# A hybrid decoder step on eight cores: two engines take out the block-inverse lifts, key units stand between them, and the page softmax and V pages move two scan steps ahead

## The chip, the cores and the metric

The kernel runs on one Trainium2 chip, the same program on all 8 cores, each with its own prompt and its own decode rows. A core has a matmul engine (TensorE, PE in the profile), a vector engine (VectorE, DVE), a scalar engine (ScalarE, ACT) and GpSimd (POOL); SyncE (SP) issues DMAs, and GpSimd issues the indirect ones (gathers). Each engine works through its own instructions in order; semaphores join them. The metric is the device time of the slowest core, in microseconds (us).

## The reference, cut to what matters

One layer with two branches on the same projections: differential attention (A) and a gated delta net (B). It is run for a prompt (1024 tokens) and for 8 decode rows that read 32 cached pages each.

```python
proj = h @ w_in      # aq ak av az | bq bk bv bz | bb ba ga gb
# branch B, prompt: chunks of 64, amat = I + strict lower part
sol = lax.linalg.triangular_solve(amat, rhs, left_side=True, lower=True, unit_diagonal=True)
u, w = sol[..., :dv], sol[..., dv:]
def step(s, xs):                      # lax.scan over the chunks
    v_new = u_c - einsum('nhcd,nhde->nhce', w_c, s)
    o = einsum(qg_c, s) + einsum(qk_c, v_new)
    s = s * gl_c + einsum('nhcd,nhce->nhde', kg_c, v_new)
# branch A, decode rows: softmax over cached pages and the own key
k_all = concatenate([past_k, ak]); v_all = concatenate([past_v, av])
o_a = _diff_attend(aq, k_all, v_all, pos, k_pos, lam)
y = sigmoid(ga) * (o_a @ w_up_a) + sigmoid(gb) * (o_b @ w_up_b)
```

## The kernel before, in words

The kernel uses chunks of 128 tokens. The projections run in fp32 as **split products**: weights and tokens are split into a high and a low part, and three 128x512 matmuls (line L1453: high by high, high by low, low by high) make one unit. Eight units (one for each 128 rows of the weights) make a tile. ScalarE makes the high part (`weights_hi`, L643), GpSimd the low part (`weights_lo`, L383), SyncE loads the raw weights into a ring of six. The decode rows ride along: `sample_unit` (L1446) multiplies the raw weights by the sample column, one unit beside each split unit.

The middle of the program, on which the change works, has these parts in this order.

1. **Inverse and scores.** The 32 unit-triangular matrices (8 chunks, 4 heads) are inverted as 32x32 diagonal blocks by substitution on VectorE: `invert(j)` for j = 0 to 30 (L1159, L1160). Between them VectorE reduces the products of the sampled queries with K pages: `scores(g)`, L1106, one call for each gather of two pages. GpSimd multiplies pages 4 to 11 (L553) and needs the reduction of an earlier one before it may write its products again. Pages 12 to 15 are both multiplied and reduced on VectorE. `SCORE_STEPS` says before which `invert(j)` a score stands. After the loop come the remaining scores of GpSimd's pages, then the chunk product `QK` (L1193), a small step (L1196), then `scores(12)` to `scores(15)`.
2. **Value tiles.** Meanwhile TensorE makes the value tiles (AV). It computes running sums (L1505) once VectorE has done `QK`, then the last units of tile 6 and tile 7, with six sample units of AK riding beside tile 7.
3. **The return of the inverse.** SyncE stores the diagonal inverses to DRAM once they are done, waits for the store and for `scores(12)` (whose buffer it reuses), and loads them as `Xc`. VectorE transposes them (L1207).
4. **Lifts.** The 32x32 inverses are lifted to 64 and then to 128 in four stages, each for two groups G of 16 matrices: 32x32 matmuls L1663 and L1664 (stage 0), L1666 to L1668 (stage 1), 64x64 matmuls L1670 (stage 2) and L1672 (stage 3). ScalarE takes each result out of PSUM (`lift`, L773 to L785) and copies the diagonal blocks (`yd_done`, L814). After both groups of a stage TensorE does two units of key tile 0.
5. **Scan.** Eight steps t. Each has `scan_r` (L1713), `scan_w` (L1721) and `scan_s` (L1728) on TensorE, between them the nine matmul groups of the next key tile, and VectorE answers each (L1238, L1243, L1250). The page softmax of the decode rows (maximum `mx1`, its transposes and products through TensorE, `scx`, the exponential on ScalarE) stands in steps 1 and 2, the sum `prs` in step 3. V pages are gathered by GpSimd (L532, a ring of two buffers) and multiplied by TensorE (L1741, `decode_next`) three groups per step from step 3, 16 groups in all: 3 each in steps 3 to 7, the last one behind the loop. After the scan come the outputs of the last chunk (L1802, L1827) and the gates and output projections.

The own key is the decode rows' key of the new token (`own_key`, `own_key_score`).

## Time and profile before

| what | value |
|---|---|
| median of 3 runs | 494.53 us (492.88 to 497.94) |
| the profiled execution | 493.74 us |
| its longest span, core 0 | 492.2 us |
| spans of the eight cores | 482.0 to 492.2 us |
| TensorE busy, core 0 | 446.6 us, 91% |
| VectorE, ScalarE, GpSimd busy | 57%, 33%, 30% |
| lift stage, first lift to first scan product, core 0 | 246.64 to 280.35 us |
| scan, to the last chunk's outputs, core 0 | 280.35 to 380.8 us |

The span runs from the first to the last instruction of a core; the device time has 1.5 us around it. A row of a timeline gives start, duration, line, operation, and in brackets the idle time of the engine just before it with what ended that idle time. In rows of stretches PEclk is the clock granted to TensorE as a share of 2.4 GHz.

### The profile page before, as it was taken

What the parts mean: (1) busy time and instruction counts of PE and PEld (TensorE: products, weight loads), DVE (VectorE), ACT (ScalarE), POOL (GpSimd) and SP (SyncE); (2) the same over time, 40 slices, a digit from 0 to 9 for tenths busy, and PEclk for the clock granted to TensorE, in tenths of its full rate; (3) what the DMA queues carried; (4) which work ended last, traced back from release to release, by engine and by line L of the source; (5) the groups of instructions that cost most, each with busy time, mean ns of one, the idle gap of its engine ahead of it and who ended that gap; (6) DMA issues with size and microseconds to landing.
All of it is one profiled execution on the core that took longest, in us unless ns stands there. A gap on an engine that the chain in (4) does not pass through costs nothing.

```text
span 492.2 us, 9753 instructions; the slowest of 8 cores (482.0 to 492.2 us)
## 1 busy us (share of the span) xinstructions
PE 446.6 (91%) x3595; PEld 317.5 (65%) x3595; DVE 282.9 (57%) x542; ACT 162.5 (33%) x327; POOL 148.6 (30%) x110
## 2 busy tenths in 40 slices
PE   1999899979899977996989999999967999999997
PEld 1777674658788646884669888887635455554453
DVE  2793478606889988885620188555611676741210
ACT  3860263247532342431382313222202234422010
POOL 0000000376576398847521221443520110010000
PEclk9999999989999997997985699999988999999999
DMA  7872006681015143416731300344694999912001
GB/s 174 275 217 64 25 0 168 176 235 33 15 31 161 44 104 112 128 49 211 170 88 44 108 0 1 95 154 140 129 310 186 263 323 257 353 48 67 2 2 44
DMA packets 30703, 61.61 MB, mean 125 GB/s; under 512 B 11448, under 2 KB 11840, under 8 KB 30656
## 3 DMA queue, kind: packets, MB, share of 16 engines
q1 hardware_dynamic: 26048, 44.20, 31.3%
q0 software_dynamic: 4608, 16.78, 11.1%
q8 instruction: 30, 0.49, 0.4%
q14 instruction: 17, 0.14, 0.1%
HBM read 58.31 MB, written 2.67 MB: 124 GB/s over the span
## 4 chain that ended last, share of the span: by engine, by line
PE 65%; DVE 17%; DMA 6%; issue 6%; ACT 3%; POOL 2%; DVEq 1%; SPq 0%; ACTq 0%; POOLq 0%
PE ps L1453 24%; PE ps L1759 7%; PE ps L1446 5%; DVE big L950 4%; DMA pages<-in_cache_v,ridx 4%; PE ps L1943 3%; PE ps L1922 3%; DVE kwork L1160 2%; DVE ps L1159 2%; DVE sc L1106 2%; PE ps L1604 2%; PE ps L1476 2%; PE ps L1741 2%; PE ps L1589 2%; PE ps L1860 2%
## 5 line engine op out<-in xcount | busy, mean ns | idle before, releaser
L519 POOL TENSOR_TENSOR sm<-sm,half 128x8 f32<-128x8 f32 (+3 forms) x18 | 23.3, 1297 | 161.3 <-DVE sm L968 62.9
L1453 PE MATMUL ps<-whi,xhi 128*128 128x512 f32 x128 | 58.5, 457 | 3.7 <-POOL wlo L383 3.7
L1453 PE MATMUL ps<-xhi,whi 128*128 128x512 f32 x128 | 54.3, 424 | 6.1 <-DVE wlo L383 6.1
L1453 PE MATMUL ps<-wlo,xhi 128*128 128x512 f32 x128 | 53.5, 418 | 0.0
L1453 PE MATMUL ps<-whi,xlo 128*128 128x512 f32 x128 | 53.3, 416 | 0.0
L1453 PE MATMUL ps<-xlo,whi 128*128 128x512 f32 x128 | 51.5, 402 | 0.0
L1453 PE MATMUL ps<-xhi,wlo 128*128 128x512 f32 x128 | 51.4, 402 | 0.0
L383 POOL TENSOR_TENSOR wlo<-wraw,whi 128x512 fp32r<-128x512 f32 x24 | 35.9, 1524 | 25.3 <-ACT whi L643 25.2
L950 DVE SCALAR_TENSOR_TENSOR big<-vmem,cst,big 128x1024 f32<-128x1024 f32 x24 | 38.0, 1583 | 2.8 <-ACT utail L666 0.6
L1453 PEld LDWEIGHTS ps<-whi,xhi 128*128 128x128 f32 x128 | 26.0, 203 | 14.7 <-issue 10.4
L1453 PEld LDWEIGHTS ps<-xhi,whi 128*128 128x128 f32 x128 | 25.0, 195 | 13.7 <-issue 9.3
L532 POOL DMA_INDIRECT pages<-in_cache_v,ridx x16 | 16.5, 1029 | 51.7 <-PE ps L1741 33.8
L1759 PE MATMUL ps<-wmem,xmem 128*128 128x512 f32 x64 | 30.8, 623 | 0.0
L1453 PEld LDWEIGHTS ps<-wlo,xhi 128*128 128x128 f32 x128 | 26.0, 203 | 6.3
L1453 PEld LDWEIGHTS ps<-whi,xlo 128*128 128x128 f32 x128 | 26.4, 206 | 4.1
L1453 PEld LDWEIGHTS ps<-xlo,whi 128*128 128x128 f32 x128 | 24.9, 194 | 5.7
L1446 PE MATMUL ps<-wraw,xcol 128*1 128x128 f32 x512 | 23.0, 271 | 6.0 <-DMA wraw<-in_w_chunks 5.2
L1453 PEld LDWEIGHTS ps<-xhi,wlo 128*128 128x128 f32 x128 | 25.0, 195 | 4.4
L1446 PEld LDWEIGHTS ps<-wraw,xcol 128*1 128x1 f32 x512 | 8.5, 81 | 25.9 <-issue 24.6
L967 DVE TENSOR_REDUCE sm<-kwork 128x8 f32<-128x512 f32 x9 | 6.1, 682 | 29.0 <-ACT kwork L837 28.9
L553 POOL TENSOR_TENSOR prod<-pages,qB 128x1024 f32<-128x1024 f32 x8 | 20.5, 2558 | 6.2 <-DVE sc L1106 6.1
L1759 PEld LDWEIGHTS ps<-wmem,xmem 128*128 128x128 f32 x64 | 12.0, 198 | 14.3 <-issue 14.3
(372 smaller groups left out, 865.7 us busy)
## 6 DMA issues: line engine op xcount, KB each, us to landing
wraw<-in_w_chunks SPq DMA_DIRECT2D x48, 256.0 KB, 3.8
wmem<-in_w_chunks SPq DMA_DIRECT2D x16, 512.0 KB, 11.2
big<-in_xT SPq DMA_DIRECT2D x8, 512.0 KB, 9.8
wraw<-in_w_chunks SPq DMA_DIRECT2D x8, 512.0 KB, 7.6
big<-in_w_out SPq DMA_DIRECT2D x8, 512.0 KB, 8.2
big<-in_w_up_b SPq DMA_DIRECT2D x4, 512.0 KB, 11.3
xmem<-in_w_up_a SPq DMA_DIRECT2D x4, 512.0 KB, 11.9
ld_dram<-big SPq DMA_DIRECT2D x32, 16.0 KB
```

The source lines that it names most:

```text
L383: ops.tensor_tensor(wlo[:, k, :], raw(n, k), whi[:, k, :].bitcast(F32), ALU.subtract).then_inc(s[lo_signal(n)[0]], 1)
L519: return nc.gpsimd.tensor_tensor(dst, src, n, ALU.pow).then_inc(signalled(signal), 1)
L532: nc.gpsimd.indirect_dma_start(page_buffer(g) if name == "cache_k" else pages[:, slot, :], None, a[name], bass.IndirectOffsetOnAxis(ap=rid ...
L553: nc.gpsimd.tensor_tensor(products(g).rearrange("p (a n) -> p a n", a=TPR), pages[:, g % PAGE_RING, :].rearrange("p (a n) -> p a n", a=TPR ...
L950: ins = V.scalar_tensor_tensor(yv, ub[:, f % 2, tap:tap + SEQ], convw[:, AH + f, tap:tap + 1], yv, ALU.mult, ALU.add)
L1106: V.tensor_reduce(sc[:, TPR * g:TPR * g + TPR, :].rearrange("p a e -> p (a e)"), products(g).rearrange("p (e d) -> p e d", d=DH), AX_X, AL ...
L1159: link(V.tensor_tensor(o3, bc(BP[:, j, j + 1:32], m), XB3[:, j, 0:m].unsqueeze(1).to_broadcast([P, n, m]), ALU.mult))
L1446: ins = T.matmul(ps[32 * g:32 * g + 1, 7, 0:HD], xcol[:, k:k + 1], raw(n, k)[:, g * HD:(g + 1) * HD], start=(k == 0), stop=(k == KD - 1), ...
L1453: ins = T.matmul(dst, left[u], right[v], start=first and i == 0, stop=last and i == 2, **more)
L1759: ins = T.matmul(bank(n % 2), xown[:, k, :], raw(n, k), start=(k == 0), stop=(k == KD - 1))
L1922: ins = T.matmul(bank((2, 0)[m] + i), src[:, k, :], w[:, k, i, :], start=(k == 0), stop=(k == AH - 1))
L1943: ins = T.matmul(bank(i), yT[:, k * P:(k + 1) * P], wout[:, k, i * W:(i + 1) * W], start=(k == 0), stop=(k == KD - 1))
```

## The change

- **Lifts.** `lift(stage)` on ScalarE takes out group 0 alone, a new one on VectorE group 1; the semaphore `lift_evac` becomes `lift_act` and `lift_dve`. TensorE does one key unit after each of the eight lifts, and each lift waits for its own group's engine. The diagonal copies are split between the two engines.
- **Sample key.** Norm, rotation and score of the own key stand between the lifts on VectorE, ahead of the scan.
- **Page softmax.** Its steps stand in scan step 0 (the exponential too), the sum `prs` in step 1.
- **V pages.** Gathers and products start in step 1. The second gather waits for `yd_done` and ScalarE's last lift.
- **Inverse and scores.** The convolution of the last feature stands ahead of `invert(0)` to `invert(3)`; seven of GpSimd's pages are scored inside the loop, one after it.
- **Weights.** ScalarE's splitting of AV and AK waits for the landing of the raw weights and for TensorE's last use of the old high part, and not for the sample unit; the sample units of AV and AK stand as two in the tile before, at k = 3, and four after it.

```diff
@@ -47,7 +47,7 @@
-SCORE_STEPS = (8, 12, 16, 20, 24, 28)
+SCORE_STEPS = (8, 11, 14, 17, 20, 24, 28)
@@ -398,7 +406,7 @@
-                    if n < BV:
+                    if n != BV:
@@ -588,9 +597,12 @@
-        gather("cache_v", 1, "lift_mm", 8)
+        po.wait_ge(*once("skmean_ready"))
+        power(sgr, sgq, half[:, 0:2], "skrs_ready")
+        po.wait_ge(*once("yd_done"))
+        gather("cache_v", 1, "lift_act", 4)
         def key_scale(t):
@@ -598,15 +610,13 @@
-        po.wait_ge(*once("skmean_ready"))
-        power(sgr, sgq, half[:, 0:2], "skrs_ready")
             if t == OWN:
-            for part in range(3 if t >= 3 else 0):
+            for part in range(3 if t >= 1 else 0):
@@ -639,7 +649,11 @@
         def weights_hi(n, k0, k1):
-                act.wait_ge(s["raw_used"], n * KD + k + 1)
+                if n == BV:
+                    act.wait_ge(s["raw_used"], n * KD + k + 1)
+                else:
+                    weights_landed(act, n, k)
+                    act.wait_ge(*(whi_freed(n, k) if k < OWN else (s["f_ready"], 2 * AH) if n == AV else (s["vt_ready"], NT)))
@@ -761,29 +774,24 @@
-        def lift(stage, G):
-            e, b0 = slice(16 * G, 16 * G + 16), LIFT_BANK[G]
-            act.wait_ge(s["lift_mm"], 2 * stage + G + 1)
-            def blocks(b, rows, n):
-                return ps[rows, b0 + b, :].rearrange("p (e n) -> p e n", n=n)
+        def lift(stage):
+            act.wait_ge(s["lift_mm"], 2 * stage + 1)
-                nc.scalar.activation(t1s[G][32:64], blocks(0, slice(32, 64), 32), ACT.Copy)
-                ins = nc.scalar.activation(t1s[G][96:P], blocks(1, slice(96, P), 32), ACT.Copy)
+                nc.scalar.activation(t1s[0][32:64], lifted(0, 0, slice(32, 64), 32), ACT.Copy)
+                ins = nc.scalar.activation(t1s[0][96:P], lifted(0, 1, slice(96, P), 32), ACT.Copy)
-                nc.scalar.activation(Xf[G][32:64, :, 0:32], blocks(0, slice(32, 64), 32), ACT.Copy, scale=-1.0)
-                nc.scalar.activation(LTe[0:32, e, 32:64], blocks(0, slice(0, 32), 32), ACT.Copy, scale=-1.0)
-                ins = nc.scalar.activation(LTe[64:96, e, 96:P], blocks(1, slice(64, 96), 32), ACT.Copy, scale=-1.0)
+                nc.scalar.activation(Xf[0][32:64, :, 0:32], lifted(0, 0, slice(32, 64), 32), ACT.Copy, scale=-1.0)
+                nc.scalar.activation(LTe[0:32, 0:16, 32:64], lifted(0, 0, slice(0, 32), 32), ACT.Copy, scale=-1.0)
+                ins = nc.scalar.activation(LTe[64:96, 0:16, 96:P], lifted(0, 1, slice(64, 96), 32), ACT.Copy, scale=-1.0)
-                    ins = nc.scalar.activation(Xf[G][64:P, 8 * i:8 * i + 8], blocks(i, slice(64, P), 64), ACT.Copy)
+                    ins = nc.scalar.activation(Xf[0][64:P, 8 * i:8 * i + 8], lifted(0, i, slice(64, P), 64), ACT.Copy)
-                    ins = nc.scalar.activation(LTe[0:64, 16 * G + 8 * i:16 * G + 8 * i + 8, 64:P], blocks(i, slice(0, 64), 64), ACT.Copy, scale=-1.0)
-            ins.then_inc(s["lift_evac"], 1)
+                    ins = nc.scalar.activation(LTe[0:64, 8 * i:8 * i + 8, 64:P], lifted(0, i, slice(0, 64), 64), ACT.Copy, scale=-1.0)
+            ins.then_inc(s["lift_act"], 1)
@@ -807,20 +815,16 @@
-        for G in range(2):
-            lift(0, G)
-        for b in range(4):
+        lift(0)
+        weights_hi(AK, RIDING, RIDING + 1)
+        lift(1)
+        weights_hi(AK, RIDING + 1, KD)
+        sample_row(AK)
+        lift(2)
+        for b in range(2):
-            ins = nc.scalar.activation(LTe[r, :, r], Yc[r], ACT.Copy)
-        ins.then_inc(once("yd_done")[0], 1)
-        weights_hi(AK, RIDING, RIDING + 1)
-        for G in range(2):
-            lift(1, G)
-        weights_hi(AK, RIDING + 1, KD)
-        for stage in range(2, 4):
-            for G in range(2):
-                lift(stage, G)
-        sample_row(AK)
+            nc.scalar.activation(LTe[r, :, r], Yc[r], ACT.Copy)
+        lift(3)
         def keys_T(t):
@@ -848,7 +852,7 @@
-            if t == 2:
+            if t == 0:
@@ -1164,18 +1168,16 @@
+        evac(6)
-        evac(6)
+        conv_taps(6)
-        invert(0)
-        conv_taps(6)
-        invert(1)
+        conv_silu(6)
-        conv_silu(6)
-        invert(2)
+        for j in range(4):
+            invert(j)
-        invert(3)
@@ -1186,8 +1188,7 @@
-        for g in range(SCORED + len(SCORE_STEPS), LATE):
-            scores(g)
+        scores(LATE - 1)
@@ -1207,13 +1208,43 @@
-        dve.wait_ge(*once("qg_done"))
-        for G in range(2):
+        def keep_inverse(G):
-            ins = V.tensor_copy(Xf[G][32:64, :, 32:64], Xc[32:64, e])
-        ins.then_inc(once("xf_done")[0], 1)
+            return V.tensor_copy(Xf[G][32:64, :, 32:64], Xc[32:64, e])
+        def lift(stage):
+            e = slice(16, 32)
+            dve.wait_ge(s["lift_mm"], 2 * stage + 2)
+            if stage == 0:
+                V.tensor_copy(t1s[1][32:64], lifted(1, 0, slice(32, 64), 32))
+                ins = V.tensor_copy(t1s[1][96:P], lifted(1, 1, slice(96, P), 32))
+            elif stage == 1:
+                V.tensor_scalar(Xf[1][32:64, :, 0:32], lifted(1, 0, slice(32, 64), 32), -1.0, None, ALU.mult)
+                V.tensor_scalar(LTe[0:32, e, 32:64], lifted(1, 0, slice(0, 32), 32), -1.0, None, ALU.mult)
+                ins = V.tensor_scalar(LTe[64:96, e, 96:P], lifted(1, 1, slice(64, 96), 32), -1.0, None, ALU.mult)
+            elif stage == 2:
+                for i in range(2):
+                    ins = V.tensor_copy(Xf[1][64:P, 8 * i:8 * i + 8], lifted(1, i, slice(64, P), 64))
+            else:
+                for i in range(2):
+                    ins = V.tensor_scalar(LTe[0:64, 16 + 8 * i:24 + 8 * i, 64:P], lifted(1, i, slice(0, 64), 64), -1.0, None, ALU.mult)
+            ins.then_inc(s["lift_dve"], 1)
+        dve.wait_ge(*once("qg_done"))
+        keep_inverse(0).then_inc(once("xf_done")[0], 1)
+        lift(0)
+        keep_inverse(1)
+        lift(1)
+        for b in range(2, 4):
+            r = slice(32 * b, 32 * b + 32)
+            ins = V.tensor_copy(LTe[r, :, r], Yc[r])
+        ins.then_inc(once("yd_done")[0], 1)
+        sample_norm(AK, "skmean_ready")
+        lift(2)
         def own_key():
@@ -1250,17 +1281,19 @@
+        own_key()
+        lift(3)
+        own_key_score()
-        dve.wait_ge(s["lift_evac"], 8)
+        dve.wait_ge(s["lift_act"], 4)
+        dve.wait_ge(s["lift_dve"], 4)
-            if t == 0:
-                sample_norm(AK, "skmean_ready")
-            if t == 2:
+            if t == 0:
@@ -1269,17 +1302,13 @@
             if t == OWN - 1:
-            if t == 2:
+            if t == 0:
-            if t == 0:
-                own_key()
             if t == 1:
-                own_key_score()
-            if t == 3:
@@ -1467,8 +1500,11 @@
-                if last and k < RIDING and n + 1 < AZ:
-                    sample_unit(n + 1, k)
+                if last and n == AV:
+                    if k < OWN:
+                        ins.then_inc(s["whi_free"], 1)
+                    if k == 3:
+                        sample_units(AK, 0, 2)
         def transposes(dst, src, n=AH):
@@ -1653,7 +1692,7 @@
-                pe.wait_ge(s["lift_evac"], 2 * stage + G - 1)
+                pe.wait_ge(s[("lift_act", "lift_dve")[G]], stage)
@@ -1707,7 +1747,8 @@
         def scan_r(c):
-            pe.wait_ge(s["lift_evac"], 8)
+            pe.wait_ge(s["lift_act"], 4)
+            pe.wait_ge(s["lift_dve"], 4)
@@ -1744,7 +1785,7 @@
         def decode_next(t, part):
-            g = 3 * (t - 3) + part
+            g = 3 * (t - 1) + part
@@ -1770,10 +1811,9 @@
-        for stage in range(4):
-            for G in range(2):
-                lift(stage, G)
-            key_tile(0, 2 * stage, 2 * stage + 2)
+        for i in range(KD):
+            lift(i // 2, i % 2)
+            key_tile(0, i, i + 1)
@@ -1784,14 +1824,14 @@
-            if t == 2:
+            if t == 0:
-            if t == 2:
+            if t == 0:
```

The order of instructions changes at three places of the middle part. The names: `prod` and `t2s` hold group 0's and group 1's products of the lifts, `big` the lifted matrices, `kwork` the diagonal inverses, `pages` their transposes.

First, TensorE, stages 2 and 3 of the lifts. Before:

```order
L1670 MATMUL ps<-prod,big 64x64 [waits lift_evac]
L1670 MATMUL ps<-prod,big 64x64 x15
L1670 MATMUL ps<-t2s,big 64x64 [waits lift_evac]
L1670 MATMUL ps<-t2s,big 64x64 x15
L1453 MATMUL ps<-whi,xhi 128x512 [waits wlo_pool]
L1453 MATMUL ps<-whi,xlo 128x512
L1453 MATMUL ps<-wlo,xhi 128x512
L1453 MATMUL ps<-whi,xhi 128x512 [waits wlo_pool]
...
L1672 MATMUL ps<-big,prod 64x64 [waits lift_evac,act_once]
```

Now:

```order
L1709 MATMUL ps<-prod,big 64x64 [waits lift_act]
L1709 MATMUL ps<-prod,big 64x64 x15
L1486 MATMUL ps<-whi,xhi 128x512 [waits wlo_pool]
L1486 MATMUL ps<-whi,xlo 128x512
L1486 MATMUL ps<-wlo,xhi 128x512
L1709 MATMUL ps<-t2s,big 64x64 [waits lift_dve]
L1709 MATMUL ps<-t2s,big 64x64 x15
L1486 MATMUL ps<-whi,xhi 128x512 [waits wlo_pool]
...
L1711 MATMUL ps<-big,prod 64x64 [waits lift_act,dve_once]
```

Two key units in a row have become one after each group of 16 or 32 lifting matmuls.

Second, VectorE between the last lifts and the first scan step. Before:

```order
L1214 COPY t2s<-kwork 32x16x32
L1215 COPY t2s<-kwork 32x16x32
L967 TENSOR_REDUCE sm<-kwork 128x8 [waits k_evac]
L968 TENSOR_SCALAR sm<-sm 128x8 [waits v_]
L1238 SCALAR_TENSOR_TENSOR t2s<-ps,egn,big 128x128 [waits lift_evac,r_ready]
```

Now, from the third stage on:

```order
L1231 COPY t2s<-ps 64x512 [waits lift_mm]
...
L995 TENSOR_TENSOR srow<-srow,sm 128x128 [waits pool_once]
...
L1234 TENSOR_SCALAR big<-ps 64x8x64 [waits lift_mm]
...
L1257 TENSOR_TENSOR srot<-srow 128x128 [waits dve_once]
...
L1262 TENSOR_TENSOR sc<-sc,cst 128x8 [waits v_,page_red]
L1263 TENSOR_REDUCE sm<-sc 128x8 [waits v_]
L971 TENSOR_REDUCE sm<-kwork 128x8 [waits k_evac]
L972 TENSOR_SCALAR sm<-sm 128x8 [waits v_]
L1269 SCALAR_TENSOR_TENSOR t2s<-ps,egn,big 128x128 [waits lift_act,lift_dve,r_ready]
```

VectorE's evacuations (L1231, L1234) and the own key (L995 to L1263) have come ahead of the first answer of the scan (L1269, which was L1238).

Third, TensorE in the first scan step. Before, with nothing of the pages in it:

```order
L1713 MATMUL ps<-qB,big 128x128 [waits lift_evac,s_done]
...
L1721 MATMUL ps<-t2s,big 128x128 [waits r_done]
...
L1728 MATMUL ps<-t2s,big 128x128 [waits ws_done,k2t_evac]
...
L1453 MATMUL ps<-whi,xhi 128x512 [waits k_evac]
```

Now:

```order
L1754 MATMUL ps<-qB,big 128x128 [waits lift_act,lift_dve,s_done]
...
L1829 MATMUL ps<-early,sm 8x128 [waits dve_once]
L1762 MATMUL ps<-t2s,big 128x128 [waits r_done]
...
L1769 MATMUL ps<-t2s,big 128x128 [waits ws_done,k2t_evac]
...
L1836 MATMUL ps<-sm,ones 128x8 [waits dve_once]
L1486 MATMUL ps<-whi,xhi 128x512 [waits k_evac]
```

The transpose L1829 and the product L1836 of the page softmax, which stood in the third step, now stand in the first.

## Rows read from the trace of the kernel before

**Rows 1.** Two of the cores: span and mean granted clock.
```profile
core 0: 492.2 us, clock 0.950
core 1: 486.4 us, clock 0.968
```

**Rows 2.** Waits of TensorE, core 0, from 170 to 395 us.
```profile
engine line waited for: us in total, times, longest us
PE ps L1741 <- DMA pages<-in_cache_v,ridx: 6.2, 2, 3.8
PE ps L1505 <- DVE sm L1196: 4.9, 1, 4.9
```

**Rows 3.** Timeline of GpSimd at 216 us: start, duration, instruction, idle before.
```profile
216.19 2.39 POOL L553 TENSOR_TENSOR prod<-pages,qB 128x1024 f32<-128x1024 f32 x1 [6.13 <-DVE sc L1106]
```

**Rows 4.** Timeline of VectorE, core 0, from 224 to 245 us.
```profile
224.12 1.22 DVE L1106 TENSOR_REDUCE sc<-prod 128x16 f32<-128x1024 f32 x1 [1.79 <-POOL prod L553]
228.24 1.22 DVE L1106 TENSOR_REDUCE sc<-prod 128x16 f32<-128x1024 f32 x1 [2.90 <-POOL prod L553]
...
231.80 1.22 DVE L1106 TENSOR_REDUCE sc<-kwork 128x16 f32<-128x1024 f32 x1
...
244.35 1.25 DVE L1207 STREAM_TRANSPOSE pages<-kwork 128x1024 f32<-128x1024 f32 x1 [3.43 <-DMA kwork<-xd_dram]
```

**Rows 5.** Stretches of core 0: busy time, granted clock, share of DMA.
```profile
core 0: us, PE busy (x) PEld busy (x) DVE busy (x) ACT busy (x) POOL busy (x), PEclk, DMA share, GB/s
228.40:235.20 6.80, 4.56 (x15) 4.01 (x16) 6.59 (x10) 0.60 (x1) 2.90 (x2) 0.50 0.45 130
246.60:255.70 9.10, 7.72 (x346) 6.17 (x346) 3.05 (x7) 8.28 (x11) 1.55 (x2) 1.00 0.43 114
255.70:279.60 23.90, 23.90 (x151) 20.63 (x151) 0.86 (x2) 9.57 (x18) 4.26 (x4) 0.50 0.23 71
280.35:374.80 94.45, 88.01 (x751) 68.60 (x750) 55.12 (x140) 18.84 (x31) 30.46 (x24) 0.98 0.43 130
374.80:380.80 6.00, 4.94 (x40) 4.00 (x38) 2.05 (x9) 2.54 (x12) 0.00 (x0) 0.72 0.08 29
380.80:492.20 111.40, 105.17 (x890) 56.73 (x890) 49.61 (x78) 25.82 (x58) 6.06 (x6) 1.00 0.49 151
```

**Rows 6.** The same for stretches of the lift stage of core 1.
```profile
257.00:259.10 2.10, 0.00 (x0) 0.01 (x1) 0.00 (x0) 2.03 (x5) 1.26 (x1) 1.00 0.00 0
259.10:264.40 5.30, 5.28 (x64) 5.30 (x64) 0.00 (x0) 3.37 (x6) 1.26 (x1) 0.67 0.12 21
264.40:267.50 3.10, 3.10 (x10) 1.94 (x9) 0.00 (x0) 1.08 (x2) 0.00 (x0) 0.50 0.38 139
267.50:271.30 3.80, 3.80 (x64) 3.80 (x64) 0.00 (x0) 1.07 (x2) 0.00 (x0) 0.97 0.00 0
```

**Rows 7.** Timeline of ScalarE: one evacuation of a lift.
```profile
248.55 0.59 ACT L774 ACTIVATE kwork<-ps 32x512 f32<-32x512 f32 x1
```

**Rows 8.** Timeline of VectorE: a tile read from PSUM.
```profile
284.75 0.69 DVE L1243 TENSOR_TENSOR t2s<-ps,s2e 128x512 f32<-128x512 f32 x1
```

**Rows 9.** Timeline of TensorE: the first product of scan steps 1, 2, 3, 6 and 7.
```profile
289.26 0.50 PE L1713 MATMUL ps<-qB,big 128*128 128x128 f32 x3
...
298.33 1.06 PE L1713 MATMUL ps<-qB,big 128*128 128x128 f32 x8
...
308.03 0.83 PE L1713 MATMUL ps<-qB,big 128*128 128x128 f32 x6
...
342.10 0.94 PE L1713 MATMUL ps<-qB,big 128*128 128x128 f32 x7
...
351.72 0.68 PE L1713 MATMUL ps<-qB,big 128*128 128x128 f32 x4 [0.19 <-DVE qB L1250]
```

**Rows 10.** Timeline of GpSimd and TensorE: a gather and the product that waits for it.
```profile
351.75 1.79 POOL L532 DMA_INDIRECT pages<-in_cache_v,ridx  x1 [2.12 <-PE ps L1741]
...
365.06 0.61 PE L1741 MATMUL ps<-pages,pr 128*2 128x128 f32 x8 [3.78 <-DMA pages<-in_cache_v,ridx]
```

More of the change, by code:

```diff
@@ L109, in _program @@
         act_once=(
-            "xcs_ready bba_evac g_exp g_ln lam_exp aq_evac exal qB_ready qT_ready q_tap3 qth_ready q2sq egO_ready yd_done pr_ready wn_ready "
+            "xcs_ready bba_evac g_exp g_ln lam_exp aq_evac exal qB_ready qT_ready q_tap3 qth_ready q2sq egO_ready pr_ready wn_ready "
             "o_gdn sth_ready szr_ready sT_ready soT_ready sgt_ready ysT_ready").split(),
@@ L114, in _program @@
             "sq_done qrot_done uq_evac qconv_done q2_done bn_used x_inv qk_done qlmean_ready "
[L115 removed]
+            "yc_done qg_done xf_done yd_done skmean_ready sk_done mx1_ready diag8_ready scx_ready prs_ready xown_ready son_ready "
             "gomean_ready sconv_done sa_used srs_ready sy_done ob_done um_done kS_used sos_ready szr_used o_mean snew oa_done "
@@ L326, in _program, with lifted @@
     LIFT_BANK = (4, 2)
+    def lifted(G, b, rows, n):
+        return ps[rows, LIFT_BANK[G] + b, :].rearrange("p (e n) -> p e n", n=n)
     def qrows(f):
@@ L362, in weights_landed, with whi_freed @@
         engine.wait_ge(s[f"w_in{j % WRING}"], 16 * (j // WRING + 1))
+    def whi_freed(n, k):
+        return s["whi_free"], (n - AV) * OWN + k + 1
     def lo_signal(n):
@@ L447, in own_pairs @@
                 if i < RAW_PAIRS:
+                    sp.wait_ge(s["raw_used"], AK * KD + KD - WRING + 2 * i + 2)
                     weights_split(sp, AK, KD - WRING + 2 * i + 1)
@@ L744, in _ @@
         tap3(6)
-        weights_hi(AV, 0, 3)
         tanh(6)
-        weights_hi(AV, 3, RIDING)
+        weights_hi(AV, 0, RIDING)
         tap3(7)
@@ L1434, in _, with sample_units @@
         T = nc.tensor
+        def sample_units(n, k0, k1):
+            for k in range(k0, k1):
+                sample_unit(n, k)
         def sample_unit(n, k):
@@ L1525, in feature_unit @@
                 ins.then_inc(s["f_ready"], 1)
+            elif f == 2 * AH - 1:
+                ins.then_inc(s["whi_free"], 1)
         def features(f, between=None):
@@ L1540, in features @@
                 feature_unit(f, k)
-                if f == 2 * AH - 1 and k < RIDING:
-                    sample_unit(AV, k)
+                if f == 2 * AH - 1 and k == 3:
+                    sample_units(AV, 0, 2)
                 for stage, c in (between or {}).get(k, ()):
@@ L1628, in _ @@
         features(7)
+        sample_units(AV, 2, RIDING)
         def value_tile(t, k0, k1):
@@ L1695, in _ @@
         value_tile(7, 0, KD)
+        sample_units(AK, 2, RIDING)
         def key_tile(t, k0, k1):
```

1 line of the change is left out of this document (removed).

## The prediction

> **What bounds the kernel now.** I read the spans of the cores first, then TensorE's waits, then the stretches of core 0. Core 0 is the slowest; core 1 is 5.8 us shorter and has a higher mean clock [rows 1]. TensorE is busy nearly throughout, so there are three ways to gain: end one of its waits, take less work between two points, or run the same work at the full clock.
>
> The waits of the middle part are two [rows 2]: 4.9 us for VectorE's small step before the running sums, and 6.2 us for V pages in the scan. The third cost is the clock. It stands at .50 (1.2 GHz) for 6.8 us around the first wait and for 23.9 us in the lift stage [rows 5]. That second stretch is where cores 0 and 1 part. On core 1 TensorE idled 2.1 us in the lift stage, its clock then fell too (.67 in the next stretch), but after ten matmuls at .50, mostly key units, it was back at .97 [rows 6]. On core 0 the clock fell a few matmuls earlier, after an idle of only 1.4 us (9.10 less 7.72 busy), and stayed down through both 64x64 stages [rows 5]. So in this program a lift stage can lose its clock after a short idle, and how long it stays down depends on what TensorE does next.
>
> **The change part by part**, in order of time on core 0.
>
> Scores. GpSimd stood 6.13 us for the reduction of an earlier page [rows 3]; with one more score in the loop, and earlier ones, that wait goes. VectorE then loses its two waits for GpSimd, 1.79 + 2.90 = 4.7 us [rows 4]. That bounds the gain from above, because VectorE's own work between stays and GpSimd has 6.13 to give. QK, 4.7 us sooner, is ready at about 225.8, which is where TensorE arrives (the wait began at 230.6 less 4.9). So the wait of 4.9 goes, and with it the half clock around it: 6.8 us at .50, of which 4.56 were busy, cost 2.3 [rows 5]. TensorE would be at the first lift at 246.6 - 4.9 - 2.3 - .7 (two sample units moved ahead) = 238.7.
>
> What is late next: the return of the inverse. `scores(12)` ended at 231.80 + 1.22 = 233.0, the load landed at 244.35, so 11.3 us, and the transpose took 1.25 [rows 4]. With `scores(12)` 4.6 sooner the transpose ends at 241.0. There is a second condition: the store of the inverse. The loop now holds one score of 1.22 more ahead of its end, so the store starts and lands that much later, which gives about 241.9. I take 241.5. TensorE then idles some 2.8 us (241.5 - 238.7) ahead of the first lift, and the lift stage starts 5.1 us sooner than at 246.6.
>
> Splitting of the weights, and sample units in another place. The same instructions. What they could change is the wait of TensorE for low parts in the AV stage. I count nothing, with 1.5 us to either side.
>
> Lifts. The full-clock length follows from core 0: 246.60 to 280.35 is 33.75; less 1.4 idle and half of 23.9 it is 20.4 [rows 5]. The evacuations hide behind a key unit and the other group's lift: 2 x .59 on ScalarE [rows 7] against .7 and 1.1 to 1.9. VectorE's are new. A tile of 128x512 from PSUM took .69 [rows 8], so each is bounded by .6 and .7, up to 3 x .7 = 2.1 in stage 1, which is 0.3 longer than its cover of 1.8. I count .5 for the whole. At full clock the scan would start at 241.5 + 20.4 + .5 = 262.4.
>
> The Trainium skill, "VectorE: DVE Perf Modes", Specifications, says that VectorE sits closer to SBUF and ScalarE closer to PSUM, which speaks against moving half the PSUM reads to VectorE. The trace has .69 for 512 columns on VectorE, .59 on ScalarE; by these the nine moved evacuations would cost .9 us more engine time, all of it beside TensorE's work.
>
> The clock. I expect the fall again: the idle of 2.8 us ahead of the first lift is longer than the 1.4 and 2.1 after which it fell on cores 0 and 1, and the same small matmuls follow. What brought it back was a run of key units: six L1453 and more on core 1, and on core 0 the units at the end of the stage. The new order has no two key units in a row before the last lift, so I expect .50 until the scan starts. If the clock falls 4.5 us after the first lift, the stage takes 4.5 + 2 x (20.4 - 4.5) = 36.3. The scan starts at 241.5 + 36.3 + .5 = 278.3, only 2 us sooner than now. With a fall at 2 or at 9 us it would be 280.8 or 273.8.
>
> Own key and page softmax. The own key's score, about 2.2 us of small dependent steps, and the first mean of the keys, .9, stand on VectorE ahead of its first answer. TensorE's cover is one key unit, three more, the first product and three more: .7 + 2.0 + 1.3 + 2.0 = 6.0. So 0 to 1 us; the step that now has the softmax takes 9.7 instead of the 9.07 of a plain one [rows 9].
>
> Scan. From [rows 9]: a plain step is 298.33 - 289.26 = 9.07, one with three V groups (342.10 - 308.03)/3 = 11.36, so a group is .75 or so. Step 6 was 9.6 with three. Step 7 was 374.8 - 351.7 = 23.1, with 3.8 + 2.4 of waits, four groups (3.0) and, by the mean clock of .98 over the 94.45 us of the scan [rows 5], some 3.4 us at half clock (1.7): 12.2 without them. The waits are the gather that is issued at 351.75 and lands for the product at 365.06 [rows 10], beside the loads of the next weights, and its successor. The new order has the softmax in step 0 (9.7), three groups in steps 1 to 5 (56.8), one in step 6 (9.6 - 1.5 = 8.1) and none in step 7 (12.2): 86.8 instead of 94.45 [rows 5]. The exit ran at .72 for 6.0 us [rows 5]; at full clock it is 4.3. From there 111.4 to the end, unchanged.
>
> **Sum.** 278.3 + 86.8 + 4.3 + 111.4 = 480.8, and 1.5 around the span: 482.3, say 482. The profiled execution, 493.7, is .8 under the median of 494.5, well inside the spread of the runs, so I add nothing.
>
> **The rivals.**
>
> The clock holds, or comes back soon. For it: on core 1 the same 64x64 matmuls ran at .97 after the recovery [rows 6], so they can hold the full clock. At full clock throughout it is 262.4 + 204.0 = 466.4; with a fall of some 6.6 us as on core 1 (3.5 by the mean of .67 and 3.1 [rows 6]) and the smaller losses of before, 470 to 474. Against it: all cores need it, since the slowest counts, and cores with a long and a short fall stand side by side today. The Trainium skill, "TensorE: Matmul & The Clock Gate", HAM oscillation, explains the throttling by the gaps in which TensorE waits for data; by that rule the work between lifts, without gaps, would hold the clock. Against it stands 23.90 us busy out of 23.90 at .50 on core 0.
>
> The V pages stay late (the change does not do what it says there). Their buffers come free later than planned if step 1 starts before the exponential is ready. Price: the 6.2 of waits and 1.7 of clock remain, 490.
>
> The other side: the page softmax stops step 0. TensorE's queue is in order, so behind its wait for `mx1` stand `scan_w`, `scan_s` and all key units. The chain is VectorE's evacuation, GpSimd's power for the sample key, rotation, last evacuation, score, then the transposes. It decides once it is longer than its cover of 6.0 by the 12.5 us that the sum has gained, plus 5: 17.5 of standing gives 500. Nothing in the rows is near that: the whole chain is some 6 to 8 us of work, half of it ahead of the last lift.
>
> **How the numbers follow.** Half clock through the lifts .57; full clock .20; short fall .12; V pages still late .08; slower .03. The first four make the kernel faster or leave it near 490. A measurement of this kernel tells a change from none at about 1%, 489.6 and 499.5. Of the V case half lies above 489.6, and I keep .05 for small losses added to the likeliest case: faster .87, same .10, slower .03. The likeliest case alone spans 477 to 487 (the fall at 9 or 2 us, and 1.5 to either side). The range must reach both the full clock and the late pages: 466 to 489.
>
> **What would show it.** TensorE's wait at the running sums under 1 us; an idle of 2 to 3 us before the first 32x32 matmul at about 241; PEclk .50 from a few us after it up to the scan; no wait of V products for DMA; last scan step near 12 us; scan to last outputs near 91 us. The prediction is wrong if the clock of the lift stage comes back, if GpSimd's score chain finds another holder than VectorE, or if the load of the inverse takes another time than 11.3 us with other DMAs beside it.

## The result and the profile after

The changed kernel takes 490.62 us (median of 10 runs, 488.09 to 493.14), the kernel before 495.05 us (median of 10). The ratio is 0.9897, with a 95% interval of 0.9864 to 0.9930: a gain of 1.0%, where 2.5% was forecast. The profiled execution took 489.79 us. The forecast of 482 and its range of 466 to 489 were too low. Some executions of every kernel are slower throughout, with a lower clock on cores of one die (four cores); they are left out of the experiments below, six of eleven in experiment 4 and at most three elsewhere.

The cores of the changed kernel and their clocks, which answer to [rows 1]:

```profile
core 0: 482.5 us, clock 0.958
...
core 2: 488.2 us, clock 0.948
```

Core 2 is the slowest now, so it is read below. TensorE's waits on it from 170 to 395 us, beside [rows 2]:

```profile
engine line waited for: us in total, times, longest us
PE ps L1486 <- POOL wlo L391: 3.9, 2, 2.9
PE ps L1702 <- DVE pages L1208: 3.0, 1, 3.0
PE ps L1541 <- DVE sm L1197: 2.8, 1, 2.8
...
PE ps L1782 <- DMA pages<-in_cache_v,ridx: 0.5, 2, 0.3
```

L1782 is the product with V pages (before L1741), L1541 the running sums (L1505), L1702 the first lift (L1663), L1486 the split product (L1453). The wait for V pages is gone, 0.5 instead of 6.2. The wait at the running sums is 2.8 instead of 4.9, and it is 2.8 on all eight cores. New is the 3.0 ahead of the first lift; core 3 has 1.6 there, and the other six cores have under .5. The 3.9 for GpSimd's low parts is not new: before, it was 3.7 on core 0 and 4.2 on core 2, in five smaller pieces, though [rows 2] and the prediction do not list it.

The chain of the scores and the return of the inverse, GpSimd and VectorE on core 2, beside [rows 3, 4]:

```profile
213.48 2.41 POOL L562 TENSOR_TENSOR prod<-pages,qB 128x1024 f32<-128x1024 f32 x1 [2.19 <-DVE sc L1110]
...
225.56 1.22 DVE L1110 TENSOR_REDUCE sc<-prod 128x16 f32<-128x1024 f32 x1 [0.87 <-POOL prod L562]
...
229.12 1.22 DVE L1110 TENSOR_REDUCE sc<-kwork 128x16 f32<-128x1024 f32 x1
...
242.09 1.25 DVE L1208 STREAM_TRANSPOSE pages<-kwork 128x1024 f32<-128x1024 f32 x1 [3.08 <-DMA kwork<-xd_dram]
```

GpSimd still stands 2.19 us, and VectorE 0.87 where it had stood 4.7. The inverse comes back 242.09 - 230.34 = 11.75 us after `scores(12)`; on core 0 it took 9.2, on core 1 8.6.

The stretches of core 2, from the first lift (243.5) to the scan (283.9), then scan step 0, steps 1 to 5, steps 6 and 7 with the end of the scan. They answer to [rows 5]:

```profile
243.50:283.90 40.40, 39.45 (x497) 31.35 (x498) 14.51 (x33) 10.10 (x16) 6.10 (x6) 0.50 0.26 72
283.90:293.70 9.80, 9.80 (x60) 8.50 (x59) 7.02 (x19) 2.30 (x4) 0.82 (x1) 0.99 0.00 1
293.70:351.00 57.30, 56.79 (x522) 45.74 (x521) 32.94 (x82) 12.30 (x20) 23.62 (x20) 1.00 0.41 130
351.00:374.50 23.50, 22.75 (x197) 16.15 (x195) 11.99 (x27) 4.27 (x8) 4.79 (x3) 1.00 0.59 189
```

The whole lift stage runs at .50: 40.4 us, where core 0 of before had 33.6, with 23.9 of it at half clock. The other cores are alike. Taken from their first lift to their first scan product:

| core | 0 | 1 | 2 | 3 | 4 | 5 | 6 | 7 |
|---|---|---|---|---|---|---|---|---|
| before, first lift at | 246.6 | 248.5 | 245.8 | 248.6 | 244.1 | 248.0 | 248.9 | 245.4 |
| before, lift stage | 33.6 | 26.5 | 33.6 | 26.5 | 26.5 | 26.5 | 26.5 | 26.5 |
| after, first lift at | 240.4 | 239.1 | 243.5 | 241.5 | 243.7 | 241.9 | 241.3 | 245.4 |
| after, lift stage | 38.5 | 37.8 | 40.4 | 39.5 | 38.2 | 38.5 | 37.3 | 37.3 |

So the lifts start 4.9 us sooner in the mean, the lift stage is 10.2 us longer in the mean (38.5 after, 28.3 before; on the slowest core 6.8), and the scan, from its first product to the decode sums behind it, takes 89.9 to 90.7 instead of 96.1 to 99.6. In the mean over the cores the longer lift stage costs 10.2 us and the scan gains 7.5.

### The profile page after: what moved, and what is told of

The parts are those of the page before. It is cut to its first block, busy times and chain, and to the rows that moved or that the text cites. A ratio compares the mean times of both kernels' runs of the same rounds, so it can differ in the third digit from the quotient of the medians.

```text
span 488.2 us, 9791 instructions; the slowest of 8 cores (480.4 to 488.2 us)
## 1 busy us (share of the span) xinstructions
PE 444.0 (91%) x3595; PEld 318.4 (65%) x3595; DVE 289.2 (59%) x553; ACT 155.7 (32%) x316; POOL 145.8 (30%) x110
## 4 chain that ended last, share of the span: by engine, by line
PE 64%; DVE 15%; DMA 8%; issue 6%; ACT 3%; POOL 2%; SPq 1%; DVEq 0%; ACTq 0%; POOLq 0%
PE ps L1486 21%; PE ps L1800 9%; PE ps L1479 5%; DVE big L954 4%; PE ps L1983 3%; PE ps L1962 3%; DMA pages<-in_cache_v,ridx 2%; DMA big<-in_xT 2%; PE ps L1512 2%; PE ps L1642 2%; PE ps L1627 2%; DMA wraw<-in_w_chunks 2%; PE ps L1900 2%; DMA kwork<-xd_dram 2%; PE ps L1782 2%
## 5 line engine op out<-in xcount | busy, mean ns | idle before, releaser
L1486 PE MATMUL ps<-whi,xhi 128*128 128x512 f32 x128 | 58.5, 457 | 3.9 <-POOL wlo L391 3.9
L1486 PE MATMUL ps<-xhi,whi 128*128 128x512 f32 x128 | 52.9, 413 | 8.8 <-DVE wlo L391 8.8
L1486 PE MATMUL ps<-wlo,xhi 128*128 128x512 f32 x128 | 53.3, 417 | 0.0
L1486 PE MATMUL ps<-whi,xlo 128*128 128x512 f32 x128 | 53.2, 416 | 0.0
L1486 PE MATMUL ps<-xhi,wlo 128*128 128x512 f32 x128 | 50.5, 394 | 0.0
L1486 PE MATMUL ps<-xlo,whi 128*128 128x512 f32 x128 | 50.4, 394 | 0.0
L391 POOL TENSOR_TENSOR wlo<-wraw,whi 128x512 fp32r<-128x512 f32 x24 | 33.4, 1423 | 26.4 <-ACT whi L657 26.4
L954 DVE SCALAR_TENSOR_TENSOR big<-vmem,cst,big 128x1024 f32<-128x1024 f32 x24 | 36.9, 1535 | 3.3 <-ACT utail L680 1.4
L1486 PEld LDWEIGHTS ps<-whi,xhi 128*128 128x128 f32 x128 | 25.5, 200 | 14.4 <-issue 10.1
L1486 PEld LDWEIGHTS ps<-xhi,whi 128*128 128x128 f32 x128 | 24.5, 191 | 15.2 <-issue 10.8
L1486 PEld LDWEIGHTS ps<-wlo,xhi 128*128 128x128 f32 x128 | 26.0, 203 | 6.3
L1800 PE MATMUL ps<-wmem,xmem 128*128 128x512 f32 x64 | 29.6, 602 | 0.0
L1486 PEld LDWEIGHTS ps<-whi,xlo 128*128 128x128 f32 x128 | 26.2, 204 | 3.8
L1486 PEld LDWEIGHTS ps<-xlo,whi 128*128 128x128 f32 x128 | 24.4, 190 | 5.4
L1486 PEld LDWEIGHTS ps<-xhi,wlo 128*128 128x128 f32 x128 | 24.5, 192 | 4.4
L1479 PEld LDWEIGHTS ps<-wraw,xcol 128*1 128x1 f32 x512 | 9.1, 82 | 22.3 <-issue 20.9
L541 POOL DMA_INDIRECT pages<-in_cache_k,ridx x14 | 15.6, 1111 | 14.0 <-POOL prod L562 5.4
## 6 DMA issues: line engine op xcount, KB each, us to landing
big<-in_w_up_b SPq DMA_DIRECT2D x4, 512.0 KB, 12.2
```

Source lines behind the costliest of these rows:

```text
L391: ops.tensor_tensor(wlo[:, k, :], raw(n, k), whi[:, k, :].bitcast(F32), ALU.subtract).then_inc(s[lo_signal(n)[0]], 1)
L541: nc.gpsimd.indirect_dma_start(page_buffer(g) if name == "cache_k" else pages[:, slot, :], None, a[name], bass.IndirectOffsetOnAxis(ap=rid ...
L954: ins = V.scalar_tensor_tensor(yv, ub[:, f % 2, tap:tap + SEQ], convw[:, AH + f, tap:tap + 1], yv, ALU.mult, ALU.add)
L1479: ins = T.matmul(ps[32 * g:32 * g + 1, 7, 0:HD], xcol[:, k:k + 1], raw(n, k)[:, g * HD:(g + 1) * HD], start=(k == 0), stop=(k == KD - 1), ...
L1486: ins = T.matmul(dst, left[u], right[v], start=first and i == 0, stop=last and i == 2, **more)
L1800: ins = T.matmul(bank(n % 2), xown[:, k, :], raw(n, k), start=(k == 0), stop=(k == KD - 1))
```

## The experiments

Twelve experiments ran, with eleven kernels, as the last repeats the sixth. Times are medians of 3 to 7 runs; the kernel before took 494.0 to 494.6 beside them, and ratios are against it. In experiments 1, 3 and 5 the runs of one kernel differ so much that they are listed, and no ratio is given. Lift stages, in us, are those of each kernel's profiled execution. The experiments ran on three chips, so where two of them are on different chips their ratios compare better than their times.

**1. Two key units in a row again.** The changed kernel with this edit of TensorE's order:

```diff
-        for i in range(KD):
-            lift(i // 2, i % 2)
-            key_tile(0, i, i + 1)
+        for stage in range(4):
+            for G in range(2):
+                lift(stage, G)
+            key_tile(0, 2 * stage, 2 * stage + 2)
```

> The changed kernel, with TensorE's order of the lifts as it was before: both groups of a stage, then two key units in a row. Evacuations stay split between ScalarE and VectorE. Theory A (a run of long key matmuls is what brings the clock back, and one unit is too short): the stretch at half clock in the lift stage ends after the second or third pair of units, 12 to 20 us long instead of 31 to 41; the scan starts 7 to 10 us sooner than in the changed kernel (278.6 to 283.9 there), time 481 to 484. Rival B (the fall comes from the idle time ahead of the first lift and the small matmuls hold the clock down whatever stands between them): the stretch stays 30 us or more on every core, time 490 to 493.

Four runs gave 478.75, 486.00, 486.59 and 487.86. In the profiled one (486.59) six cores have lift stages of 24.8 to 30.2 us, two of 37.8 and 39.1. Core 1, whose clock came back after the first pair of units, and core 6, whose clock did not:

```profile
238.00:241.80 3.80, 2.53 (x133) 2.35 (x130) 3.56 (x4) 1.81 (x3) 3.80 (x4) 1.00 0.72 183
241.80:245.20 3.40, 3.40 (x14) 1.50 (x14) 2.72 (x6) 0.00 (x0) 1.15 (x1) 0.50 0.56 167
245.20:262.80 17.60, 17.27 (x357) 15.01 (x357) 9.79 (x23) 8.29 (x13) 4.45 (x4) 1.00 0.25 70
```

```profile
241.10:242.20 1.10, 1.06 (x67) 1.09 (x69) 1.10 (x1) 0.00 (x0) 0.76 (x1) 1.00 1.14 220
242.20:279.70 37.50, 35.13 (x440) 29.07 (x433) 14.39 (x33) 10.09 (x16) 5.86 (x6) 0.50 0.21 69
```

Theory A holds for six cores and rival B for two, and the time of 481 to 484 was met by no run. A pair is no sure cure: the slowest core sets the time, and it can be one that never recovers. Cores 0 and 2 of the kernel before show it too, whose pair of units between the two 64x64 stages did not bring the clock back.

**2. The scan part undone.** Page softmax in step 2, V pages from step 3, in the changed kernel.

```diff
-            for part in range(3 if t >= 1 else 0):
+            for part in range(3 if t >= 3 else 0):
-            g = 3 * (t - 1) + part
+            g = 3 * (t - 3) + part
-            if t == 0:        # softmax, five places
+            if t == 2:
```

> The changed kernel, with the page softmax and the V pages back in scan steps 2 and 3 and after; the own key stays ahead of the scan. If this part gives what the traces say (scan to outputs 98.4 us before, 90.6 in the changed kernel), it is 7 to 9 us slower than the changed kernel: 498 to 500, so slower than the kernel before. Rival (the shorter scan comes from elsewhere, the own key out of steps 0 and 1 or a full clock): under 3 us slower, 491 to 493.

499.1 us, 8.4 more than the changed kernel, and slower than the kernel before (ratio 1.0100, 1.0035 to 1.0166); the scan takes 95.6 to 100.2. On the slowest core the waits for V pages are back:

```profile
PE ps L1782 <- DMA pages<-in_cache_v,ridx: 8.4, 4, 4.7
```

**3. Two key units ahead of the first lift**, one after each of the first six.

```diff
+        key_tile(0, 0, 2)
         for i in range(KD):
             lift(i // 2, i % 2)
-            key_tile(0, i, i + 1)
+            if i + 2 < KD:
+                key_tile(0, i + 2, i + 3)
```

> The changed kernel, with two key units ahead of the first lift and one after each of the first six lifts, so that TensorE does 1.4 us of long matmuls in its idle time of 0.5 to 3 us while the inverse returns. Theory A (the small matmuls and the short units are what loses the clock): the clock falls all the same, a little later; the stretch stays near 30 us, time 487 to 491. Rival B (the idle time ahead of the first lift is the cause of the fall): on several cores the clock stays full or falls for under 10 us, time 475 to 482.

485.5, 487.0, 487.2 and 491.9 us. Three cores never lost the clock (lift stages 22.3 to 22.9), five did and kept it lost (32.6 to 34.8). The whole stage of core 0, then core 5 before and after the fall:

```profile
241.80:264.10 22.30, 20.69 (x484) 17.04 (x484) 13.30 (x28) 10.11 (x16) 5.64 (x6) 1.00 0.24 70
```

```profile
244.20:251.80 7.60, 5.99 (x240) 4.58 (x239) 3.61 (x7) 1.81 (x3) 1.48 (x2) 1.00 0.44 132
251.80:278.10 26.30, 26.30 (x245) 22.02 (x246) 10.04 (x23) 8.29 (x13) 3.98 (x4) 0.50 0.22 67
```

The two columns to compare are the PE busy time and PEclk: the same work is 22.3 us at 1.00, and at .50 TensorE is busy 26.30 of 26.30 us and is not given the clock back. Both theories have a part: with units in place of the idle time some cores do not fall, and once fallen, single units do not bring the clock back.

**4. A unit of key tile 0 and one of tile 1 after each lift**, later tiles one step sooner.

```diff
             key_tile(0, i, i + 1)
+            key_tile(1, i, i + 1)
...
-            if t < OWN:
-                key_tile(t + 1, k0, k1)
-            else:
+            if t + 2 < NT:
+                key_tile(t + 2, k0, k1)
+            elif t == OWN:
```

> The changed kernel, with a unit of key tile 0 and one of key tile 1 after each lift, and every later key tile one scan step sooner, so that the same work stands in another place. Theory A: six long matmuls in a row after each lift bring the clock back within a unit or two; half clock in the lift stage for 7 to 14 us, the lift stage 30 to 34 us for 5.6 us more work, the scan some 3 to 5 us shorter; time 475 to 482. Rival B: half clock through the stage, lift stage near 50 us, time 493 to 498.

487.2 us (484.0 to 489.7 in five runs), ratio 0.9871 (0.9820 to 0.9922). In the profiled run three cores do not lose the clock in the lift stage, and on the other five it comes back after 3.4 to 13.7 us; lift stages are 29.2 to 35.4 us with 5.6 us more work in them. Theory A's clock holds and its time does not: the scan was not shorter (89.4 to 91.7). On core 4, the slowest, TensorE waits 2.5 us there for ScalarE's key evacuations and 2.6 for V pages.

**5. Two units first, then pairs.**

```diff
+        key_tile(0, 0, 2)
+        for stage in range(4):
+            for G in range(2):
+                lift(stage, G)
+            if stage < 3:
+                key_tile(0, 2 * stage + 2, 2 * stage + 4)
```

> The changed kernel, with two key units ahead of the first lift and then two in a row after each of the first three stages, none after the last. Theory A (the clock stays down while single units stand between the lifts, and a pair or more can bring it back): it unites the two orders that had the best cores so far (lift stage 24.8 and 22.3 us); most cores at 23 to 29 us, a core can still stay down; time 478 to 484. Rival B (whether the clock comes back is chance and not the order): lift stages of 33 us or more on three cores or more as with single units, time 485 to 488.

476.31, 477.05, 484.23 and 485.38 us. In the profiled run (477.05) the lift stages are 19.9 to 27.3, one 30.9. The two upper runs, which have no profile, may be such in which a core stays down to the scan.

**6. The same with four units in a row after stage 1**, none after stages 2 and 3.

```diff
+        key_tile(0, 0, 2)
+        for stage, k0, k1 in ((0, 2, 4), (1, 4, 8), (2, 8, 8), (3, 8, 8)):
+            for G in range(2):
+                lift(stage, G)
+            if k1 > k0:
+                key_tile(0, k0, k1)
```

> The changed kernel, with two key units ahead of the first lift, two after stage 0, four in a row after stage 1 and none after stages 2 and 3. Theory A: twelve key matmuls in a row, 5.2 us at half clock, bring the clock back on every core before the 64x64 stages, as the last units and the scan do today; no core has more than some 12 us at half clock in the lift stage, lift stages of 22 to 29 us, slowest core 477 to 480. Rival B (the 64x64 matmuls lose the clock by themselves): it falls again in stages 2 and 3 on most cores, lift stages of 30 us or more, 486 to 490.

476.60, 477.86 and 478.17 us, ratio 0.9649 (0.9548 to 0.9749). Lift stages of 20.7 to 28.2 us. The core with the longest (core 6), from its first lift to the scan: fall, a pair without effect, four units, recovery, and the 64x64 stages at full clock:

```profile
243.60:248.50 4.90, 1.75 (x99) 1.64 (x99) 1.68 (x4) 1.81 (x3) 2.47 (x2) 1.00 0.83 175
248.50:262.10 13.60, 13.45 (x249) 10.24 (x249) 6.87 (x13) 2.76 (x5) 3.48 (x3) 0.50 0.17 55
262.10:271.80 9.70, 9.70 (x137) 9.16 (x138) 4.34 (x12) 5.52 (x8) 1.02 (x1) 1.00 0.12 27
```

Theory A again, and against B: at full clock the 64x64 stages keep it, on all eight cores. The run of four is not the whole of it: six cores had lost the clock, on four of them it came back before the run, with the pair behind stage 0 or soon after it, and on two it came back at the run.

**7. The kernel before with the scan part alone**: the norm, rotation and score of the own key ahead of the scan, page softmax in step 0, V pages from step 1.

```diff
+        sample_norm(AK, "skmean_ready")
+        own_key()
+        own_key_score()
         dve.wait_ge(s["k_evac"], 1)
         mean_groups(rb, "kmean_t")
...
-            for part in range(3 if t >= 3 else 0):
+            for part in range(3 if t >= 1 else 0):
```

> The kernel before, with the scan part of the change alone: own key ahead of the scan, page softmax in step 0, V pages from step 1. Theory: the part gives 7 to 9 us of its own, whatever the lifts do: scan to outputs 90 to 91 us instead of 98.4, time 486 to 488, which is faster than the whole change. Rival (it needs the other parts, since the own key is not ready in time on VectorE and TensorE stands in step 0): step 0 of 14 us or more, time 490 to 494.

483.19 us, ratio 0.9767 (0.9686 to 0.9848). This part alone does better than the whole change, by 6 to 7 us. The slowest core has the lift stage of most cores of before, 26.5 us, and a scan of 90.1; its largest wait from 260 to 375 us:

```profile
PE ps L1667 <- ACT big L779: 2.2, 1, 2.2
```

No V page is waited for. The gain of 11.4 us is more than the 8 of the scan. In this profiled run no core had a long lift stage, which may account for the rest; why none had is open.

**8. Experiment 1 with every evacuation on ScalarE.** The `lift(stage, G)` of before, after `xf_done` for both groups; VectorE has none.

> The order of TensorE of the first experiment (pairs of lifts, then two key units), and every evacuation of the lifts on ScalarE, as before. Theory: the split between two engines is worth a wait of 1 to 2 us after stage 0 and stage 1 (five more evacuations of .59 in a row), so 1 to 3 us slower than with the split, 487 to 490, and lift stages 1 to 4 us longer on cores that have their clock. Rival (the evacuations are hidden either way): within 1 us of it, about 486.

486.9 us (485.4 to 488.2), ratio 0.9854 (0.9752 to 0.9956), against the 478.75 to 487.86 of experiment 1, on another chip. Lift stages 24.7 to 39.0, in the same range. No gain of the second engine is seen, and with the spread of experiment 1 one of a few us is not excluded either.

**9. The kernel before with single units**, the reverse of experiment 1: nothing else is changed.

```diff
-        for stage in range(4):
-            for G in range(2):
-                lift(stage, G)
-            key_tile(0, 2 * stage, 2 * stage + 2)
+        for i in range(KD):
+            lift(i // 2, i % 2)
+            key_tile(0, i, i + 1)
```

> The kernel before, with one edit on TensorE alone: one key unit after each of the eight lifts instead of two after each stage. Theory A (single units between the lifts keep a fallen clock down): the stage's half clock lasts from the fall to the scan on every core, some 20 us, where six of eight cores had 6.8 before; the slowest core is as before, whose two long cores had 24 already, or some us later, and the median core 5 to 8 us longer; time 495 to 502. Rival B (the longer half clock of the change comes from its idle time ahead of the first lift or from the evacuations on VectorE): the cores keep lift stages of 26 to 27 us, with two long ones at most, time 492 to 496.

503.4 us, ratio 1.0153 (1.0098 to 1.0209): slower by 7.6 us by the ratio, and slower than either theory had it. Lift stages are 34.0 to 37.2 on all eight cores, where six had 26.5 and two 33.6. Core 2, from its first lift to the scan:

```profile
249.50:258.66 9.16, 6.78 (x250) 5.02 (x249) 3.05 (x5) 7.57 (x10) 1.46 (x2) 1.00 0.42 111
258.66:286.00 27.34, 27.34 (x248) 22.52 (x247) 0.86 (x2) 10.28 (x19) 4.65 (x5) 0.50 0.16 46
```

There is no second engine here and no new idle time ahead of the first lift, so the single units are the cause of the longer lift stage. It is not the whole of the time: the scan also takes longer, 99.4 us in the mean of the cores against 97.7 before, and why is open.

**10. Four units first, then two pairs.** As experiment 6, with `key_tile(0, 0, 4)` ahead and two units each after stages 0 and 1.

> The run-of-four kernel, with four key units ahead of the first lift, then stage 0, two units, stage 1, two units, stages 2 and 3. It fills more of the idle time while the inverse returns and has no run of four behind stage 1. Theory A: cores that fall in stage 1 have pairs only and some stay down through the 64x64 stages, lift stages from 19 to 33 us, slowest core near 480. Rival B (the idle time ahead of the first lift is what counts): the first lift starts with no idle time ahead of it, the clock holds on most cores, 470 to 474.

483.9 us, ratio 0.9794 (0.9754 to 0.9834), 6 us slower than the kernel of experiment 6. Lift stages are 27.0 to 29.9. On all eight cores the clock falls 9 to 13 us after the first lift and stays down to the scan (17 to 20 us). The order has also made a new wait: a unit that was pulled ahead waits 2.2 us for GpSimd's low part, on every core. Core 0, from its first lift:

```profile
241.30:253.90 12.60, 8.19 (x334) 6.49 (x334) 6.62 (x11) 4.57 (x8) 3.59 (x3) 1.00 0.17 52
253.90:271.00 17.10, 17.10 (x138) 16.21 (x138) 6.55 (x19) 5.52 (x8) 2.10 (x3) 0.50 0.29 93
```

So the fall does not need idle time right ahead of the first lift, of which there is none here, as there was none in the kernel before; this core stood idle 4.4 us within the first 12.6, the new wait among them. And stages 2 and 3, without units between them, stay at .50 once they are at .50 (17.10 busy of 17.10).

**11. Experiment 6 with VectorE's scores and inverse as before.**

```diff
-SCORE_STEPS = (8, 11, 14, 17, 20, 24, 28)
+SCORE_STEPS = (8, 12, 16, 20, 24, 28)
...
-        scores(LATE - 1)
+        for g in range(SCORED + len(SCORE_STEPS), LATE):
+            scores(g)
```

> The run-of-four kernel, with VectorE's scores and inverse in the order of before (six scores in the loop). By the score term of the prediction (the two waits for GpSimd, 4.7 us, and what follows them) it is 3 to 5 us slower than the run-of-four kernel, 481 to 483: a wait of 4 to 6 us at the running sums instead of 2.8, and a first lift 3 to 5 us later. Rival (the return of the inverse through DRAM, 9 to 12 us, covers the difference): under 1 us.

480.2 us, ratio 0.9719 (0.9676 to 0.9761), 2.5 us slower than its neighbour below, less than the forecast 3 to 5, and the two intervals overlap. The wait at the running sums (core 0), the same on all cores within .1:

```profile
PE ps L1544 <- DVE sm L1200: 5.5, 1, 5.5
```

The first lift comes 5.5 us later in the mean of the cores (249.4 against 243.9 in experiment 12), a little more than forecast. But the lift stage is 2.3 us shorter in the mean: five of eight cores do not lose the clock in it at all, and in experiment 12 one. So part of what the scores cost came back through the clock.

**12. Experiment 6 again.**

> The run-of-four kernel again, unchanged, in more rounds beside these, for its interval against the kernel before: 0.963 to 0.968 of it.

477.7 us, ratio 0.9663 (0.9630 to 0.9697). This version beats both kernels, by 17 us the one before and by 12 to 13 the change.

## Why the prediction was wrong

The direction, the places of gain and loss and the half clock up to the scan were right; the size was not: 482.3 forecast against 489.8 for the profiled execution. By the prediction's own bounds (489.6 to 499.5 is "same") the median of 490.62 is "same", to which it gave .10, though the interval of the ratio leaves out 1. The step that failed is the term of the lift stage at half clock, 36.8 with its waits: it let the clock fall 4.5 us after the first lift, where on the slowest core it fell .3 us ahead of it, and the stage took 40.4. It carries half of the miss. The terms, on the slowest core:

| term | forecast | measured | off by |
|---|---|---|---|
| first lift | 241.5 | 243.5 | 2.0 |
| lift stage, with .5 of waits | 36.8 | 40.4 | 3.6 |
| scan and exit, 86.8 + 4.3 | 91.1 | 93.0 | 1.9 |
| to the end of the span, and 1.5 around it | 112.9 | 112.9 | 0 |

**Lift stage.** The clock was to fall 4.5 us after the first lift. The prediction gives no source for the 4.5; on cores 0 and 1 of before it was 9.1 and 12.4. On core 2 it fell at 243.2, ahead of the first lift at 243.5, so the full doubling of 20.4 applied, which makes 40.8. On the other cores it fell 1.8 to 9.5 us after it, and their stages are 37.3 to 39.5 as well, since 2.6 to 2.9 us of idle time stood in them where .5 was counted (cores 6 and 0), ahead of the second lift and a sample unit. The forecast took a middle moment of the fall for the slowest core, and its early case was a fall 2 us after the first lift; on the slowest core it was earlier than that. That is the error, with the idle time. The prediction's reason for the fall, 2.8 us of idle time ahead of the first lift, held on core 2 (3.0) and in part on core 3 (1.6); the other six cores had under .5 there and fell all the same, after .6 to 2.6 us of idle time within the stage. Its reason for the length, no two key units in a row, is what the experiments bear out: the same instructions in another order give long stages on every core (9), on two of eight (1) or on none (6, 12).

**First lift.** The mean of the eight cores is 242.1, close to 241.5, but by other parts, so that is partly luck. On core 2 `scores(12)` ended at 230.3 where the forecast had 228.4, and the inverse took .4 more to come back; that is most of the 2.0. The wait at the running sums was to vanish and is 2.8: on core 0 VectorE's QK started at 226.1 and not at 224.7, as GpSimd still held VectorE .9 and the inverse ended 1.8 later, and TensorE came there 1.2 sooner than forecast. The half clock around it is gone on five of eight cores. The return of the inverse, 11.3 in the forecast, took 8.6 to 11.75. Experiment 11 has the part as a whole: 5.5 us at the first lift, 2.5 in the time.

**Scan.** Near the forecast, 1.9 over it in all: .5 of waits for V pages, softmax step 9.8 (9.7 forecast), steps 1 to 5 57.3 (56.8), step 6 8.8 (8.1), step 7 12.4 (12.2), exit 4.6 (4.3). Experiment 2 gives 8.4 for the part and experiment 7 11.4. The Trainium skill's sentence that ScalarE sits closer to PSUM and VectorE closer to SBUF ("VectorE: DVE Perf Modes", Specifications) fits the single evacuations of the changed kernel, .59 us on ScalarE and .68 on VectorE for 32x512 from PSUM (core 0); in the kernel's time no effect is seen (experiment 8).

**Rivals.** The rival of a full or soon regained clock was given .32 together. Its price of 466 to 474 is too low even where the clock comes back: experiment 6 has 478 with lift stages of 20.7 to 28.2, and the 3.9 us by which first lift and scan were missed are in it too. Its reason, that work without gaps holds the clock, fits core 0 of experiment 5, which had .4 us of idle time in its 19.9 and kept 1.00; that such work brings a fallen clock back does not hold. Cores 0 and 5 of experiment 3 both stood idle 1.6 us, over the whole stage and in its first 7.6 us. Core 0 kept 1.00; core 5 fell, and then worked without a gap at .50 to the end. The Trainium skill ("TensorE: Matmul & The Clock Gate", HAM oscillation) ties the loss to gaps in which TensorE waits for data. The profiled runs of before, of the change and of experiments 3 and 9 agree in so far as every fall followed idle time (1.4 us on core 0 of before, 3.0 on core 2 of the change). The range was too narrow upward because the misses add up: 2.0 + 3.6 + 1.9 is what lies between 482 and 490.

The three parts added up (scan -11.4 in experiment 7, single units +7.6 in experiment 9, scores -2.5 in experiment 11) give -6.3 against the -4.4 measured; they were taken from different surroundings, and the rest of 2 us is within their intervals.

## What to carry to other kernels

Where small matmuls stand at half clock, count how much of the full-size work stands in one run between them: spreading cover evenly, one unit behind each small piece, hides evacuations and was worst for the clock here. Keep pairs and a longer run of full-size work for the place behind the likeliest fall: two units ahead of the lifts, then a pair, then four, with no instruction of TensorE added or removed, were worth 12 to 13 us. How much of it is the run of four alone is not shown. And where eight cores each draw their own moment of the fall, forecast the slowest, not the middle one.

## What the runs showed of the hardware

- The 64x64 matmuls of stages 2 and 3, without units between them, kept the clock that they found: 1.00 on all cores of experiments 6 and 12, .50 on core 0 of experiment 10 (17.10 busy of 17.10). The lift stage ran in 22.3 us at 1.00 on one core of experiment 3, and on another stayed at .50 with TensorE busy 26.30 of 26.30 us.
- After a fall, single key units of three 128x512 matmuls between lifts did not raise the clock before the scan or the units just ahead of it on any core of the changed kernel (27 to 41 us at half clock) nor on any of experiment 9 (20 to 27 us). With pairs it was back after 3 to 17 us on six of eight (experiment 1). In experiments 6 and 12, where it had fallen on 13 of 16 cores, it was back on seven before the run of four and on six within it or .2 us behind its end.
- The fall comes at another moment on each core of one execution, in the changed kernel from .3 us ahead of the first lift (core 2) to 9.5 us after it (core 6).
